# Moving twelve modulation blocks, the softmax sums and the query copies in a two-layer trunk

**Profile.** The page is one execution under the profiler, slowest core; times in us unless marked ns, Lnnn a source line. Parts: engine busy times, 40 slices in busy tenths (PEclk is TensorE's granted clock), DMA queues, the critical chain, the costliest instruction groups (busy, mean ns, idle before and its releaser), DMA issues.

```text
span 1268.1 us, 26666 instructions; the slowest of 8 cores (1259.5 to 1268.1 us)
## 1 busy us (share of the span) xinstructions
PE 1151.5 (91%) x8436; PEld 736.4 (58%) x8436; DVE 707.3 (56%) x1288; ACT 745.6 (59%) x1241; POOL 184.0 (15%) x266
## 2 busy tenths in 40 slices
PE   2586999999999999999999999998879999999997
PEld 1234455568888887555555555455435554657886
DVE  1358477653455334576666511259668887536743
ACT  2376577579999998654434411368676775524431
POOL 2041423230010110100000000006102222001100
PEclk8697999899999999999999999999879999999999
DMA  9992513174546731763343154362204555718902
GB/s 181 179 209 44 134 40 124 34 156 90 101 73 113 135 68 35 116 107 65 66 67 51 32 101 76 57 139 61 48 2 84 101 101 88 134 58 142 153 17 67
DMA packets 37186, 115.70 MB, mean 91 GB/s; under 512 B 6080, under 2 KB 15840, under 8 KB 35904
## 3 DMA queue, kind: packets, MB, share of 16 engines
q0 software_dynamic: 22736, 86.43, 40.9%
q1 hardware_dynamic: 13904, 27.17, 7.1%
q10 hardware_dynamic: 416, 0.40, 0.1%
HBM read 188.69 MB, written 5.85 MB: 153 GB/s over the span
## 4 chain that ended last, share of the span: by engine, by line
PE 75%; DVE 10%; issue 5%; ACT 5%; DMA 4%; POOL 0%; DVEq 0%; ACTq 0%; SPq 0%; POOLq 0%
PE ps L2080 19%; PE ps L2157 13%; PE ps L1184 8%; PE ps L1172 8%; PE ps L2493 5%; PE ps L1424 3%; DMA wkv<-w_kv 3%; PE ps L1528 2%; PE ps L1019 2%; PE ps L1031 2%; PE ps L686 2%; PE ps L2253 1%; PE ps L463 1%; PE ps L1195 1%; PE ps L2472 1%
## 5 line engine op out<-in xcount | busy, mean ns | idle before, releaser
L1217 ACT ACTIVATE pt<-ps 128x1024 bf16<-128x1024 f32 x240 | 221.6, 1113 | 9.2 <-PE ps L1172 9.2
L2080 PE MATMUL ps<-h2s,wup 128*128 128x385 bf16 (+3 forms) x1408 | 199.0, 302 | 5.4 <-DMA wup<-w_up_r 2.4
L2080 PEld LDWEIGHTS ps<-h2s,wup 128*128 128x128 bf16 x1408 | 137.7, 98 | 65.7 <-issue 7.3
L2093 ACT ACTIVATE ct<-ps,consts 128x384 f32<-128x384 f32 (+2 forms) x110 | 71.2, 648 | 137.5 <-PE ps L2080 96.0
L1067 ACT ACTIVATE pt<-ps 128x518 bf16<-128x518 f32 (+5 forms) x160 | 86.6, 567 | 37.3 <-PE ps L1031 35.4
L2118 DVE SCALAR_TENSOR_TENSOR ct<-ps,consts,ct 128x258 f32<-128x258 f32 (+3 forms) x110 | 64.9, 590 | 71.8 <-ACT ct L2093 71.8
L2157 PE MATMUL ps<-actT,wdn 128*128 128x384 bf16 (+1 forms) x528 | 100.6, 348 | 0.0
L2493 PE MATMUL ps<-h2p,wup 128*128 128x512 bf16 x352 | 89.5, 383 | 2.7 <-DVE ct L2515 1.9
L2002 POOL DMA_DIRECT2D wup<-w_up_r x66 | 35.7, 543 | 380.5 <-PE ps L2080 262.9
L456 ACT ACTIVATE sqr<-xTs 128x384 bf16<-128x384 f32 (+2 forms) x64 | 30.0, 470 | 103.1 <-DVE xTs L1385 103.0
L1385 DVE SCALAR_TENSOR_TENSOR xTs<-ps,mod,xTs 128x384 f32<-128x384 f32 (+2 forms) x64 | 35.0, 552 | 96.6 <-PE ps L2157 76.0
(11 more groups left out here) (297 smaller groups left out, 2147.5 us busy)
## 6 DMA issues: line engine op xcount, KB each, us to landing
wup<-w_up_r POOLq DMA_DIRECT2D x66, 512.0 KB, 6.2
wa<-w_mod POOLq DMA_DIRECT2D x36, 512.0 KB, 10.2
wdn<-w_down_r POOLq DMA_DIRECT2D x8, 704.0 KB, 10.0
wdx<-w_down_r POOLq DMA_DIRECT2D x8, 704.0 KB, 14.8
wm<-w_mod POOLq DMA_DIRECT2D x8, 512.0 KB, 15.6
woute<-w_out_e POOLq DMA_DIRECT2D x2, 2048.0 KB, 27.2
xTs<-xc SPq DMA_DIRECT2D x2, 1536.0 KB, 24.3
xab<-xc SPq DMA_DIRECT2D x4, 768.0 KB, 9.8
```

The source lines that it names most:

```text
L1217: A.activation(pt[q % npt][:].rearrange("p i h w -> p i (h w)"), ps[:, h.b:h.b + 2, :], AF.Exp, scale=units[u]["scale"]).then_inc(h.empty, 1)
L2080: ins = T.matmul(banks[h.b][:, 0:c1 - c0], wup[q % 4][:, kc, w0:w0 + 128], U["h"][:, kc, c0:c1], start=(kc == 0), stop=(kc == 7))
L2093: A.activation(ct[i % 4][:, 0:v1 - v0], banks[hg.b][:, s_:s_ + v1 - v0], AF.Identity, bias=cb[:, jj:jj + 1], scale=cw[:, jj, 1:2]).then_in ...
```

**Timings so far.**

- median of three runs: 1267.74 us
- the profiled execution's own time: 1269.13 us
- its span on the slowest core (core 2): 1268.1 us
- PE busy: 1151.5 us (91%)
- ScalarE (ACT) busy: 745.6 us (59%)
- VectorE (DVE) busy: 707.3 us (56%)
- GpSimd (POOL) busy: 184.0 us (15%)
- latent attention of layer 0, 275 to 492 us: PE 216.46, ACT 208.31, DVE 91.10 us busy of 217
- joint stage of layer 1, 850 to 892 us: PE 35.30, ACT 33.28, DVE 37.83, POOL 21.81 us busy of 42; DMA share 0.22

**Task.**

```python
def modulation(cond, w_mod, b_mod):
    m = jax.nn.silu(cond) @ w_mod + b_mod            # (1024) @ (1024, 6144), per layer
    return jnp.split(m[..., None, :], 6, axis=-1)

def softmax_attend(q, k, v, scale, bias=None, sink=None):
    s = jnp.einsum('bqhgd,bthd->bhgqt', q, k) * scale
    if sink is not None:                             # a learned logit joins the sum of each row
        p = softmax(concatenate([s, sink]))[..., :-1]
    ...
for l in range(DEPTH):                               # 2 layers
    sh1, sc1, g1, sh2, sc2, g2 = modulation(cond, W['w_mod'][l], W['b_mod'][l])
    h = rmsnorm(x, g_mix) * (1 + sc1) + sh1
    o = even_mixer(h) if l == 0 else odd_mixer(h)    # layer 1: rotary q/k, sink, window for latents
    x = x + g1 * o
    h = rmsnorm(x, g_ffn) * (1 + sc2) + sh2
    x = x + g2 * conv_ffn(h, ...)
```

**Change tried.** Twelve of the 36 blocks leave layer 0's attention, which now makes two at each of its twelve places. They are layer 1's blocks 8 to 19 (the mixer's gate, and shift and scale of the feed-forward), and the order of layer 1's blocks is changed so that these come last. They go through the four up-weight buffers: four are loaded during the down projection, where the up weights were loaded, and eight inside the joint stage. TensorE multiplies one at each of turns 1 to 12 of the joint stage, into spare columns of the query tiles' PSUM bank. The up weights of layer 1 are loaded after the last of them. The joint stage's copies of query tiles go from ScalarE to VectorE. The two sums with the sink leave VectorE; ScalarE reads them from PSUM, with the sink as the bias of two Ln operations of 64 partitions in place of one of 128.

```diff
+MODS += [(1, b_) for b_ in [4, 5, 6, 7, 0, 1, 2, 3, 20, 21, 22, 23] + list(range(8, 20))]
         def mod_load(k):
-            if k >= 15:
+            if k >= 40:
+                G.wait_ge(mod_mm.sem, k - 3)
+            elif 15 <= k < 36:
                 G.wait_ge(mod_mm.sem, k - 2)
...
+            return wup[k % 4], ld_wm[k % 4]          # mod_at for k >= 36
             def ja_fin(t, one):
-                r_ = rt[t % 2]
-                A.wait_ge(cp_sum.sem, base_cp + t + 1)
-                A.activation(r_, r_, AF.Ln).then_inc(own_act.sem, own_act.one())
+                A.wait_ge(hp_pv.sem, base_pv + t + 1)
+                if t >= 2:
+                    A.wait_ge(hp_fin.sem, base_fin + t - 1)
+                A.activation(r_[0:64], acc[64:128, 0:W], AF.Ln, bias=esink[64:128, s0:s0 + 1])
+                A.activation(r_[64:128], acc[0:64, W:2 * W], AF.Ln, bias=esink[0:64, s1:s1 + 1]).then_inc(own_act.sem, own_act.one())
...
-                V.tensor_scalar_add(r_[0:64], acc[64:128, 0:W], esink[64:128, s0:s0 + 1])
-                V.tensor_scalar_add(r_[64:128], acc[0:64, W:2 * W], esink[0:64, s1:s1 + 1]).then_inc(cp_sum.sem, cp_sum.one())
...
-            units[2 * j]["mods"] = list(range(12 + 3 * j, 15 + 3 * j))
+            units[2 * j]["mods"] = [12 + 2 * j, 13 + 2 * j]
...
-                for q in range(4):
-                    up_load(NJ + q)
+                for k in range(36, 40):
+                    mod_load(k)
...
+            if 3 < i <= 15:
+                s1_h[i].before.append((mod_add.sem, 36 + i - 3))
         def s1_lin(i):
             room(h)
+            if 3 <= i < 15:
+                joint_mod(36 + i - 3, h)
...
+        def joint_mod(k, h):
+            w, sg = mod_at(k)
+            T.wait_ge(sg.sem, 16 * ((k - 36) // 4 + 2))
+            for m in range(2):
+                for kc in range(8):
+                    ins = T.matmul(banks[h.b][:, 384 + 2 * m:386 + 2 * m], w[:, kc, m * 128:(m + 1) * 128],
+                                   siluc[:, kc, :], start=(kc == 0), stop=(kc == 7))
+            ins.then_inc(mod_mm.sem, mod_mm.one())
...
         def q_act(t):
-            if t < 16:
-                s1_copy(t + 2)
+            pass
         def q_dve(t):
             if t >= 2:
                 s1_sin(t)
+            if t < 16:
+                s1_copy(V, V.tensor_copy, t + 2)
+            if 1 <= t < 13:
+                V.wait_ge(s1_h[t + 2].full, s1_h[t + 2].at)
+                mod_dve(35 + t, banks[6][:, 384:388])
         def q_pool(t):
             if t >= 2:
                 s1_rest(t)
+            if 2 <= t < 10:
+                mod_load(38 + t)
+            if t == 13:
+                G.wait_ge(mod_mm.sem, 48)
+                for q in range(4):
+                    up_load(NJ + q)
```

More of the change, by code:

```diff
@@ L32 @@
 CHUNKS = [(0, 384, 384), (384, 768, 768), (768, 1152, 1152), (1152, 1536, 1536), (1536, 1920, 1920), (1920, 2048, 2048)]
-MODS = [(l_, b_) for l_ in range(2) for b_ in [4, 5, 6, 7, 0, 1, 2, 3] + list(range(8, 24))]
+MODS = [(0, b_) for b_ in [4, 5, 6, 7, 0, 1, 2, 3] + list(range(8, 24))]
+MODS += [(1, b_) for b_ in [4, 5, 6, 7, 0, 1, 2, 3, 20, 21, 22, 23] + list(range(8, 20))]
 DFF = 2816
@@ L357, in mod_load @@
             l, blk = MODS[k]
-            if k >= 15:
+            if k >= 40:
+                G.wait_ge(mod_mm.sem, k - 3)
+            elif 15 <= k < 36:
                 G.wait_ge(mod_mm.sem, k - 2)
-            elif k >= 8:
+            elif 8 <= k < 15:
                 G.wait_ge(mod_mm.sem, min(k - 7, 4))
@@ L367, in mod_at @@
                 return wm8[k], ld_w8[k]
-            return (wm[k - 8], ld_wm[k - 8]) if k < 12 else (wa[k % 3], ld_wa[k % 3])
+            if k < 36:
+                return (wm[k - 8], ld_wm[k - 8]) if k < 12 else (wa[k % 3], ld_wa[k % 3])
+            return wup[k % 4], ld_wm[k % 4]
         def mod_pe(k, h, col=0):
@@ L886, in joint_attention @@
             W, n, npt = SEQ, len(units), len(pt)
-            base_pv, base_fin, base_rl, base_cp = hp_pv.n, hp_fin.n, hp_rl.n, cp_sum.n
+            base_pv, base_fin, base_rl = hp_pv.n, hp_fin.n, hp_rl.n
             hs = []
@@ L924, in ja_fin @@
             def ja_fin(t, one):
-                r_ = rt[t % 2]
-                A.wait_ge(cp_sum.sem, base_cp + t + 1)
-                A.activation(r_, r_, AF.Ln).then_inc(own_act.sem, own_act.one())
+                un, r_ = units[t], rt[t % 2]
+                acc = banks[un["acc"].b]
+                s0, s1 = un["sink"]
+                A.wait_ge(hp_pv.sem, base_pv + t + 1)
[3 more added lines that the diff above has]
+                A.activation(r_[64:128], acc[0:64, W:2 * W], AF.Ln, bias=esink[0:64, s1:s1 + 1]).then_inc(own_act.sem, own_act.one())
                 A.wait_ge(own_act.sem, own_act.n)
@@ L964, in ja_vector @@
                         fill[2](t)
-                    if 0 <= t - lag < n:
-                        ja_sums(t - lag)
                     if t >= lag + 1:
@@ L1977, in late @@
             again.append(mem.alloc("woute2", [8, 1024], BF16))
-            for k in range(15, 36):
+            for k in range(15, 28):
                 mod_load(k)
@@ L1981, in late @@
             G.dma_start(out=again[0][:], in_=d_woute).then_inc(ld_woe.sem, ld_woe.dma())
-            for k in range(36, 48):
+            for k in range(28, 36):
                 mod_load(k)
@@ L2023, in build_program @@
         A.wait_ge(gm_done.sem, 2)
-        A.wait_ge(mod_add.sem, 48)
+        A.wait_ge(mod_add.sem, 36)
         cs = window(0, nchunks(TS), 0, 0)
@@ L2199, in build_program @@
         G.dma_start(out=wino[:], in_=d_wino).then_inc(ld_wino.sem, ld_wino.dma())
-        V.wait_ge(mod_add.sem, 48)
-        A.wait_ge(gm_done.sem, 4)
-        A.wait_ge(mod_add.sem, 48)
+        V.wait_ge(mod_add.sem, 36)
+        A.wait_ge(gm_done.sem, 3)
+        A.wait_ge(mod_add.sem, 36)
         h1p = mem.alloc("h1p", [8, TP], BF16)
@@ L2323, in s1_values, with s1_copy @@
                     ins.then_inc(sv[j // 4].full, 1)
-        def s1_copy(i):
+        def s1_copy(e, copy, i):
             h, n = s1_h[i], tiles[i][2]
-            A.wait_ge(h.full, h.at)
+            e.wait_ge(h.full, h.at)
             if i >= 4:
-                A.wait_ge(sw_rope.sem, i - 3)
-            A.copy(qg[i % 4][:, 0:n], banks[h.b][:, 0:n]).then_inc(h.empty, 1)
+                e.wait_ge(sw_rope.sem, i - 3)
+            copy(qg[i % 4][:, 0:n], banks[h.b][:, 0:n]).then_inc(h.empty, 1)
         def s1_swap(i):
@@ L2382, in build_program @@
         s1_values()
-        s1_copy(0)
-        s1_copy(1)
+        s1_copy(A, A.copy, 0)
+        s1_copy(A, A.copy, 1)
         s1_values_act()
@@ L2632, in build_program @@
         NP2.out0 = n_out.n
+        for e in (A, V):
+            e.wait_ge(gm_done.sem, 4)
+            e.wait_ge(mod_add.sem, 48)
         G.wait_ge(sw_rope.sem, sw_rope.n)
```

**After the run.** New time over old: 1.0174, so slower.

The changed kernel takes 1289.63 us (median of 4 runs, 1288.78 to 1290.41) where the kernel before takes 1267.26 us beside it: slower by 22.4 us, a ratio of 1.0174 with a 95% interval of 1.0162 to 1.0187. The forecast of 1268.8 us, and its range up to 1275, missed it.

What follows compares the result with a forecast made beforehand. ScalarE's exponentials pace layer 0's attention, VectorE the joint stage. Gains and costs, 5.6 - 5.4 us, nearly cancel; contention between swaps and loads adds 1 us: 1268.8 us predicted, range 1262 to 1275.

Steps and rivals of the forecast that it cites:

- Layer 0's attention, two blocks per burst in place of three: Layer 0's latent attention: ScalarE waits 0.45 us less at each of twelve bursts, giving 5 us back.
- The first query copy on VectorE, behind the key tiles: Start of the joint stage: tile 2's copy stands behind two key tiles on VectorE, starting 2.6 us later.
- The loop of copy, swap and sine product: Joint stage on VectorE: 4.7 us for two turns, 2.35 us each, so nothing won on the 2.36 us pace.
- The end of the stage: End of the joint stage: it no longer trails behind VectorE, giving back about 1 us.
- The eight block loads inside the stage: Joint stage: 512 KB blocks land 6.2 us after issue, issued about 2.3 turns ahead of use; costs 4 us.
- contention with the swaps: Joint stage: swaps and loads contend, on top of a near-zero sum, making the kernel 1 us slower.
- The 3.84 us from copy to product: Joint stage: time from the end of a tile's copy to its swap's landing (852.89 to 856.73), used in the 4.7 us loop.
- The strongest way to the other side: Blocks and swaps land early, the joint turn is about 2.2 us, time 1262 us; faster by over 0.2% had 0.30.

**Why the prediction was wrong.**

The main cause of the loss is the bulk traffic put beside the query tiles' swaps. The changed kernel takes 1289.6 us, 1.0174 of the kernel before. With the eight block loads of the joint stage left out it takes 1275.2 us (1.0069), with the four up-weight loads moved behind the last query tile 1280.1 (1.0110), and with both 1267.7 us (1.0010). By these ratios about 21 of the 22 us are these loads, 13 for the blocks and 8 for the up weights. They cost time by making the swap transfers late: the median from issue to landing of a swap's transfer rises from 2.0 to 4.7 us, the longest wait for one in the chain is 9.04 us, and five such waits make up 38.9 us of the stage. The waits for the blocks themselves are not it: with every load in place but no product waiting for one, the kernel took 1290.5 us (1.0178).

Point by point:

- Layer 0's attention, two blocks per burst in place of three, was to give 5 us back. Right: ScalarE's idle time there fell by 4.8 us.
- The first query copy on VectorE, behind the key tiles, was to start 2.6 us later. Right: with the moves between engines alone it came 4.5 us after the first score in place of 1.9. Left out was that TensorE, idle for 3.17 us meanwhile in the changed kernel, falls to half its clock (a granted clock of 0.50 in the next 4 us).
- The loop of copy, swap and sine product was to hold the turn at 2.35 us. The number came out by luck, for another reason. With the moves alone and the swaps undisturbed the turn was 2.40 us, but ScalarE set it, with no gap: exponentials of 1.01 us, two Ln of 0.47 and an Exp of 0.42. It had given up a copy of 0.37 and one Ln of 0.42 us. That exchange, 0.15 us a turn, had no term. Nor does the loop matter for the loss: with copies and sums back on their old engines the kernel took 1284.4 us (1.014), and 18 of the 22 us remained.
- The end of the stage was to give back about 1 us. It did not: the time from the last sine product to the first score against the core's own latent keys was 4.0 us before and 4.9 us with the moves alone. That kernel took 1270.2 us, a ratio of 1.0035 or 4 us, where the late start less this gain made 1.6 us.
- The eight block loads inside the stage were to cost 4 us, by landing 6.2 us after issue and being waited for by TensorE, and contention with the swaps was to add about 1 us. This is the step that failed. The blocks landed 7.4 us after issue and TensorE waited 3.8 us for them, but taking those waits away gained nothing; the loads cost 13 us, and by the contention. The 3.84 us from copy to product was taken from a stage in which the DMA engines had a share of 0.22 and was kept for a stage in which they had 0.73 (852 to 896 us) and moved 133 GB/s.
- The four up-weight loads, which move from the down projection to turn 13, had no term at all. They cost 8 us: 2 MB issued in 2.2 us, just ahead of the last swaps, which then made VectorE wait 5.87, 3.29 and 2.33 us and held back the start of the windowed attention.
- The twelve products that TensorE makes in the stage had no term either. They cost about 2 us, by subtraction.
- The strongest way to the other side, swaps and blocks landing in time, did not happen. Even with no bulk at all in the stage the kernel was level with the one before (ratio 1.001, 1.000 to 1.002), since the moves and the products take back what layer 0 gives.

Why a small transfer suffers from a large one fits the Trainium skill, page "DMA: Bandwidth & Descriptors", section "Queues, rings and completion order": each DMA engine takes turns between the queues that have work, a whole packet at a time. The trace agrees in that the swaps, on a queue of their own, are delayed by loads on another, 2.0 to 4.7 us; it does not show the turns themselves. What the runs leave open is how the delay splits between the engines' turns, the path into the core's memory, and DMA engines that have simply too much to move: by the packets' own times, the twelve loads and the swaps ask for about 47 us of all 16 engines (an estimate), and the stage took 45 us before.

**What to carry to other kernels.**

Before bulk loads are put into a stage, look for small transfers that its engines wait for there: their landing time is part of the pace, and it must be taken for the DMA share after the change, not before. Look at the longest landings and at the chain, as a median can hide them: with the up-weight loads moved behind the last query tile the median was 2.4 us and one wait still 9.34 us. Count also the loads that the change displaces, and where they now start. A stage with a DMA share of 0.22 looks free, yet 6 MB in it cost over 20 us through 130 KB a turn.

**What was not expected of the hardware.**

- One transfer of a swap, 64.8 KB between two places of the core's own memory, landed 2.0 us after issue alone, 4.7 us (median) beside blocks of 512 KB, and 6.1 us when no product waited for a block and the first blocks were issued closer together. In the changed kernel the waits for it in the chain reached 9.04 us.
- Giving the swaps a turn more before anything waits for them, with the sine product behind the copy, took the ratio from 1.0174 to 1.0165 only, as TensorE's waits for blocks rose from 3.8 to 10.1 us, two of them on the chain. With no product waiting for a block either it was 1.0137. In the latter the first turns ran at 2.5 us, and the swaps then landed later still (6.1 us).
- TensorE's clock. The changed kernel's windows (PE, PEld, DVE, ACT and POOL busy, granted clock, DMA share, GB/s):

```profile
844.00:848.00 4.00, 1.00 (x10) 0.64 (x7) 3.60 (x9) 2.12 (x3) 0.00 (x0) 0.93 0.01 2
848.00:852.00 4.00, 3.79 (x46) 2.66 (x47) 1.01 (x3) 0.56 (x1) 0.82 (x2) 0.50 0.13 33
```

After a wait of 3.17 us for the first copy, TensorE worked at a granted clock of 0.50, its lower level of 1.2 GHz, and a query tile's eight products took 1.90 us in place of 1.05. In 852 to 896 us the clock was 0.86, where the kernel before had 0.96 in its 850 to 892 us. So a long wait for a swap can cost more than itself: after the one of 9.03 us the next tile's eight products took 1.77 us on the chain. How much of the loss this is was not measured.
